# Feed-forward up step: one matmul of 512 columns on the high weights in place of two of 256

**Profile.** The page is one execution under the profiler, slowest core; times in us unless marked ns, Lnnn a source line. Parts: engine busy times, 40 slices in busy tenths (PEclk is TensorE's granted clock), DMA queues, the critical chain, the costliest instruction groups (busy, mean ns, idle before and its releaser), DMA issues.

```text
span 4080.6 us, 49577 instructions
## 1 busy us (share of the span) xinstructions
PE 3626.7 (89%) x21340; PEld 3005.8 (74%) x21340; DVE 1922.8 (47%) x3052; ACT 1432.2 (35%) x2472; POOL 129.0 (3%) x167
## 2 busy tenths in 40 slices
PE   7988989795998988578798999997998989899898
PEld 6976979653797966377597987894565979756697
DVE  4524555404455544533455533552334777703476
ACT  3423444411344422110244433441442545412354
POOL 0000000000000000021000000001001000000000
PEclk9987999897998988576798997998999999999899
DMA  6542545445454523621454542532003545422253
GB/s 221 187 119 75 186 157 186 128 130 170 142 186 153 186 89 105 206 73 62 155 186 153 186 134 71 181 124 62 17 24 114 195 136 186 165 83 73 72 181 110
DMA packets 444712, 547.72 MB, mean 134 GB/s; under 512 B 54311, under 2 KB 386716, under 8 KB 444364
## 3 DMA queue, kind: packets, MB, share of 16 engines
q1 hardware_dynamic: 443692, 542.45, 41.0%
q0 software_dynamic: 800, 2.10, 0.2%
HBM read 542.41 MB, written 2.10 MB: 133 GB/s over the span
## 4 chain that ended last, share of the span: by engine, by line
PE 84%; DVE 9%; ACT 4%; POOL 2%; issue 1%; DMA 1%; SPq 0%; POOLq 0%; DVEq 0%; ACTq 0%
PE ps L184 17%; PE ps L185 17%; PE ps L186 16%; PE ps L176 16%; PE ps L194 3%; PE ps L272 3%; PE ps L947 3%; PE ps L404 1%; PE ps L1496 1%; PE ps L1123 1%; POOL small L453 1%; PE ps L2328 1%; POOL junk L2064 1%; PE ps L1266 1%; ACT junk L494 1%
## 5 line engine op out<-in xcount | busy, mean ns | idle before, releaser
L184 PE MATMUL ps<-a 128*128 128x256 f32 (+1 forms) x4840 | 1488.7, 308 | 51.1 <-DVE a L543 35.0
L185 PE MATMUL ps<-a 128*128 128x256 f32 (+1 forms) x4840 | 1486.2, 307 | 0.0
L186 PE MATMUL ps<-a 128*128 128x256 f32 (+1 forms) x4840 | 1482.9, 306 | 0.0
L674 DVE TENSOR_TENSOR a<-ring,a 128x1024 fp32r<-128x1024 f32 x726 | 847.5, 1221 | 401.2 <-ACT a L668 401.2
L184 PEld LDWEIGHTS ps<-a 128*128 128x128 f32 x4840 | 936.1, 193 | 100.4 <-issue 22.1
L186 PEld LDWEIGHTS ps<-a 128*128 128x128 f32 x4840 | 934.7, 193 | 40.2
L185 PEld LDWEIGHTS ps<-a 128*128 128x128 f32 x4840 | 936.2, 193 | 37.9
L668 ACT ACTIVATE a<-ring 128x1024 fp32r<-128x1024 f32 x726 | 715.4, 1047 | 365.8 <-PE ps L186 226.5
L765 ACT ACTIVATE tmp<-ps 128x256 f32<-128x256 f32 x176 | 67.4, 383 | 518.1 <-PE ps L186 518.1
L771 DVE TENSOR_TENSOR a<-tmp,ps 128x256 f32<-128x256 f32 x176 | 74.1, 421 | 309.1 <-ACT tmp L765 309.1
L176 PE MATMUL ps<-ring,xt 128*128 128x512 f32 (+1 forms) x512 | 209.7, 570 | 4.3 <-ACT xt L1057 2.9
(11 more groups left out here) (306 smaller groups left out, 3245.2 us busy)
## 6 DMA issues: line engine op xcount, KB each, us to landing
ring<-in_ffn_w_in_dram SPq DMA_DIRECT2D x242, 1024.0 KB, 6.7
ring<-in_ffn_w_out_dram SPq DMA_DIRECT2D x121, 1024.0 KB, 5.0
ring<-in_ada_w_dram SPq DMA_DIRECT2D x48, 1024.0 KB, 6.1
ring<-in_gla_w_in_dram SPq DMA_DIRECT2D x12, 1024.0 KB, 5.5
ring<-in_rwkv_w_rkv_dram SPq DMA_DIRECT2D x12, 1024.0 KB, 5.0
ring<-in_na_w_qkv_dram SPq DMA_DIRECT2D x12, 1024.0 KB, 5.2
ring<-in_swa_w_qkv_dram SPq DMA_DIRECT2D x10, 1024.0 KB, 5.1
ring<-in_swa_w_o_dram SPq DMA_DIRECT2D x8, 1024.0 KB, 5.0
```

The costliest lines, as they stand in the source:

```text
L184: pe.x.matmul(out, lh, rh, start=start and i == 0, stop=False)
L185: pe.x.matmul(out, lh, rl, start=False, stop=False)
L186: ins = pe.x.matmul(out, ll, rh, start=False, stop=stop and i == n - 1)
L674: dve.x.tensor_tensor(lo, raw, hi.bitcast(F32), SUB).then_inc(*K.s.dve.up("lo", name, f, j))
```

**Timings so far.**

- time, median of 3 runs: 4062.94 us (4056.75 to 4069.78)
- the profiled execution: its time, its span: 4082.44 us, 4080.6 us
- busy: PE, PEld (weight loads): 3626.7 us (89%), 3005.8 us (74%)
- busy: DVE (VectorE), ACT (ScalarE): 1922.8 us (47%), 1432.2 us (35%)
- the chain that ended last: PE, DVE, ACT: 84%, 9%, 4%
- of it the three matmuls of `mm3` (L184, L185, L186): 17%, 17%, 16%
- granted TensorE clock, mean over the span: 0.911 of full speed
- HBM read: 542.41 MB

**Computes.**

```python
def swiglu(x, w_in, w_out):                       # x (256, 1024), all in float32
    gate, up = jnp.split(x @ w_in, 2, axis=-1)    # w_in (1024, 5632)
    return (jax.nn.silu(gate) * up) @ w_out       # w_out (2816, 1024)

def conv_ffn(h, w_in, conv_w, conv_b, w_out):
    u = h @ w_in
    u = conv_general_dilated(u, conv_w, ...) + conv_b   # three taps over positions, per channel
    a, g = jnp.split(u, 2, axis=-1)
    return (jax.nn.silu(g) * a) @ w_out
```

**Change tried.** For each of the eight slices of the contraction, the high weights meet both parts of x in one matmul of 512 columns (high x into the first half of a bank, low x into the second), and the low weights meet high x in one of 256 columns into the first half. Gate and up part now take a bank each, in two turns of two banks. ScalarE copies the second halves to SBUF and VectorE adds the first halves to them; silu, gate product and the taps of the convolution read that sum from SBUF.

```diff
+def up_bank(K, j, n):
+    return K.ps[:, 2 * (j % 2) + n, :]
+
+def pe_up(pe, bank, wh, wl, x2):
+    for k in range(8):
+        pe.x.matmul(bank, wh[:, k, :], x2[:, :, k, :], start=k == 0, stop=False)
+        ins = pe.x.matmul(bank[:, 0:T], wl[:, k, :], x2[:, 0, k, :], start=False, stop=k == 7)
+    return ins
+
+def halves_of(K, j):
+    banks = K.ps[:, 2 * (j % 2):2 * (j % 2) + 2, :].rearrange("p n (h t) -> p n h t", t=T)
+    return banks[:, :, 0, :], banks[:, :, 1, :]
+
+def act_low(K, act, f, j):
+    s = K.s
+    act.wait_ge(*s.pe.at("up", "u", f, j))
+    if j >= 2:
+        act.wait_ge(*s.dve.at("h", f, j - 2))
+    act.x.activation(v3(K.gu[j % 2], T), halves_of(K, j)[1], AF.Copy).then_inc(*s.act.up("low", f, j))
+
+def dve_sum(K, dve, f, j):
+    s, gu = K.s, v3(K.gu[j % 2], T)
+    dve.wait_ge(*s.act.at("low", f, j))
+    dve.x.tensor_tensor(gu, gu, halves_of(K, j)[0], ADD).then_inc(*s.dve.up("sum", f, j))
...
 def pe_core(K, pe, f):
-        if j >= 4:
-            pe.wait_ge(*s.dve.at("h", f, j - 4))
+        if j >= 2:
+            pe.wait_ge(*s.dve.at("sum", f, j - 2))
...
-            mm3(pe, bank[:, n * T:(n + 1) * T], [((wh[:, k, :], wl[:, k, :]), (xh[:, k, :], xl[:, k, :])) for k in range(8)]
-                ).then_inc(*s.pe.up("up", name, f, j))
+            pe_up(pe, up_bank(K, j, n), wh, wl, x2).then_inc(*s.pe.up("up", name, f, j))
...
 def act_silu(K, act, f, j):
-    act.wait_ge(*s.pe.at("up", "u", f, j))
-    if j >= 3:
-        act.wait_ge(*s.dve.at("h", f, j - 3))
-    act.x.activation(K.sg[j % 3], K.ps[:, j % 4, 0:T], AF.Silu).then_inc(*s.act.up("silu", f, j))
+    g = K.gu[j % 2][:, 0:T]
+    act_low(K, act, f, j)
+    act.wait_ge(*s.dve.at("sum", f, j))
+    act.x.activation(g, g, AF.Silu).then_inc(*s.act.up("silu", f, j))
 
 def dve_gate(K, dve, f, j):
+    dve_sum(K, dve, f, j)
     dve.wait_ge(*s.act.at("silu", f, j))
-    dve.x.tensor_tensor(K.ffn[f].ht[j % 2], K.sg[j % 3], K.ps[:, j % 4, T:2 * T], MULT).then_inc(*s.dve.up("h", f, j))
+    dve.x.tensor_tensor(K.ffn[f].ht[j % 2], gu[:, 0:T], gu[:, T:2 * T], MULT).then_inc(*s.dve.up("h", f, j))
...
 def act_taps(K, act, f, j):
-    act.wait_ge(*s.pe.at("up", "u", f, j))
-    if j >= 2:
-        act.wait_ge(*s.dve.at("h", f, j - 2))
+    act_low(K, act, f, j)
+    act.wait_ge(*s.dve.at("sum", f, j))
...
-        act.x.activation(c[:, cs], K.ps[:, j % 4, cs], AF.Identity, scale=tap(K, M, n, j, 1),
+        act.x.activation(c[:, cs], K.gu[j % 2][:, cs], AF.Identity, scale=tap(K, M, n, j, 1),
...
 def dve_taps(K, dve, f, j):
+    dve_sum(K, dve, f, j)
...
-        u, o = K.ps[:, j % 4, n * T:(n + 1) * T], c[:, n * T:(n + 1) * T]
+        u, o = K.gu[j % 2][:, n * T:(n + 1) * T], c[:, n * T:(n + 1) * T]
...
 def ffn_memory(K, f, w_in, w_out):
-    c.xs = [v3(K.arena(2048, F32R), T) for _ in range(2)]
+    c.x2 = K.arena(4096, F32R).rearrange("p (n k t) -> p n k t", n=2, t=T)
+    c.xs = [c.x2[:, n] for n in range(2)]
```

More of the change, by code:

```diff
@@ L697, in pe_down @@
     ins.then_inc(*s.pe.up("down", f, j, t))
+def up_bank(K, j, n):
[18 more added lines that the diff above has]
+    dve.x.tensor_tensor(gu, gu, halves_of(K, j)[0], ADD).then_inc(*s.dve.up("sum", f, j))
 def pe_core(K, pe, f):
-    s, (xh, xl) = K.s, K.ffn[f].xs
+    s, x2 = K.s, K.ffn[f].x2
     for j in range(NF):
-        bank = K.ps[:, j % 4, :]
         if j == 0:
             pe.wait_ge(*s.dve.at("xl", f, "all"))
-        if j >= 4:
-            pe.wait_ge(*s.dve.at("h", f, j - 4))
+        if j >= 2:
+            pe.wait_ge(*s.dve.at("sum", f, j - 2))
         for n, name in enumerate("gu"):
@@ L761, in act_silu @@
     s = K.s
-    act.wait_ge(*s.pe.at("up", "u", f, j))
-    if j >= 3:
-        act.wait_ge(*s.dve.at("h", f, j - 3))
-    act.x.activation(K.sg[j % 3], K.ps[:, j % 4, 0:T], AF.Silu).then_inc(*s.act.up("silu", f, j))
+    g = K.gu[j % 2][:, 0:T]
+    act_low(K, act, f, j)
+    act.wait_ge(*s.dve.at("sum", f, j))
+    act.x.activation(g, g, AF.Silu).then_inc(*s.act.up("silu", f, j))
 def dve_gate(K, dve, f, j):
-    s = K.s
+    s, gu = K.s, K.gu[j % 2]
+    dve_sum(K, dve, f, j)
     dve.wait_ge(*s.act.at("silu", f, j))
-    dve.x.tensor_tensor(K.ffn[f].ht[j % 2], K.sg[j % 3], K.ps[:, j % 4, T:2 * T], MULT).then_inc(*s.dve.up("h", f, j))
+    dve.x.tensor_tensor(K.ffn[f].ht[j % 2], gu[:, 0:T], gu[:, T:2 * T], MULT).then_inc(*s.dve.up("h", f, j))
 def down_ready(K, f):
@@ L2128, in conv_memory @@
     M.f, M.i, M.part, M.tag, M.tiles = f, i, part, ("f", f), (2 * part, 2 * part + 1)
-    M.ca = [K.tmp[:, 0, n * 512:(n + 1) * 512] for n in range(2)]
+    M.ca = [K.tmp[:, 1, n * 512:(n + 1) * 512] for n in range(2)]
     K.conv[f] = M
@@ L2732, in program @@
         K.tmp = v3(sb("tmp", 2 * D), D)
-        K.sg = [K.tmp[:, 0, n * T:(n + 1) * T] for n in range(3)]
+        K.gu = [K.tmp[:, 0, n * 512:(n + 1) * 512] for n in range(2)]
         K.gb = v3(sb("gb", 2 * D), D)
```

**Estimate beforehand.** The prediction took TensorE to bound the feed-forward steps: 4063 us less 43 us on matmuls plus 15 us at network ends made 4035 us, set to 4033 us for a little more per-instruction saving, range 4016 to 4052 us.

**Outcome.** Slower: a run takes 2.1% more time than it did.

The changed kernel takes 4146.85 us (median of 4 runs, 4144.85 to 4151.44) against 4063.68 us before: a ratio of 1.0207, 95% interval 1.0192 to 1.0223. It is 83 us slower where 30 us faster was forecast.

What follows compares the result with a forecast made beforehand.

Steps and rivals of the forecast that it cites:

- TensorE sets the pace of a step and waits for no one.: Feed-forward step, read from the first network: TensorE runs back to back, VectorE's last weight split ending 3.65 us early.
- The added work hides inside a network, since down runs one step late and the banks are wanted later.: Inside networks: 1.4 us more before the split h hides; the bank pair is read some 6 us before wanted again.
- A 512-column matmul saves 11 ns on two of 256, 43 us in all.: Up matmuls: 229 ns replaces a pair's 239.6 ns, 16 times a step, 22 steps, 11 networks; all on the path.
- Each network's end grows by 1.4 us.: Last down matmuls of each network: the wait for the split h lengthens by 1.4 us, 11 times, 15 us.
- The sum: 43 us saved by the matmuls, less 15 us at the ends.: Whole kernel: 4063 - 43 + 15 = 4035 us, put at 4033 us for a little more per-instruction saving.
- The strongest way to the other side: Up matmuls: two stretches of x stream no faster than two matmuls, giving 4078 us; slower by over 0.3% had 0.07.
- 583 and 690 ns assumed: Added to every step: 583 ns for ScalarE's 128x512 copy from PSUM, 690 ns for VectorE's addition of that size.

**Why the prediction was wrong.**

The main cause: in the three convolution networks the added addition, and the taps that wait for it, make a step of the chain that goes back and forth between ScalarE and VectorE 9.52 us long, where TensorE needs 8.39 us. Those networks went from 582.8 to 658.1 us, 75 us, and this is the loss: the medians lie 83 us apart, the two profiled executions 64 us, and in these everything else was 11 us shorter. It was shown from both sides. With the new matmuls kept and the copy and addition left out in the convolution networks (which leaves out the product of high weights and low x there), the step fell to 8.39 us and the kernel took 4070.2 us against 4075.1 us before on the same chip. With the old matmuls and the copy and addition kept there, the step stayed at 9.52 us and the kernel took 4146.4 us. Of the two new instructions it is the one on VectorE that counts: with the copy alone the step was 8.38 us, with the addition alone 9.51 us.

Point by point:

- *TensorE sets the pace of a step and waits for no one.* True in the plain networks (8.50 us a step before, 8.39 after, no gap inside). This was read from the first network, where the last weight split ended 3.65 us before TensorE wanted it, and carried over to all eleven: that is the step that failed. A convolution network has a longer chain on ScalarE and VectorE (taps, four tap additions, silu, product). The trace of before shows its own length where it does not wait for TensorE, in the first steps of such a network (VectorE; L674 the three weight splits that open a step, L2212 the first tap addition):

```profile
3160.09 3.50 DVE L674 TENSOR_TENSOR a<-ring,a 128x1024 fp32r<-128x1024 f32 x3 [0.52 <-ACT a L668]
3163.50 0.48 DVE L2212 SCALAR_TENSOR_TENSOR tmp<-ps,cols,tmp 128x255 f32<-128x255 f32 x1
...
3167.75 3.50 DVE L674 TENSOR_TENSOR a<-ring,a 128x1024 fp32r<-128x1024 f32 x3 [0.52 <-ACT a L668]
```

  7.66 us: the tap addition follows the splits with no wait, where it later waits 0.75 us for taps held up by TensorE. So there were 8.50 - 7.66 = 0.84 us to spare, and the change adds 1.85 us from the start of the new addition to the first tap addition: 7.66 + 1.85 = 9.51 us, and 9.52 us were measured. The length and the room were in the profile before; VectorE's busy share (71% of a convolution network, 137.7 of 193.7 us) does not show it, since most of the rest is waits for ScalarE in turn.

- *The added work hides inside a network, since down runs one step late and the banks are wanted later.* It hides in the plain networks. In the others TensorE stops ahead of every down step for the low part of `h`: 66 waits of 63.0 us in all, where before each network had one, of 3.5 us at its end.

- *A 512-column matmul saves 11 ns on two of 256, 43 us in all.* The up part went from 5.75 to 5.64 us, so 7 ns are saved per pair, not 11. A pair of 512 and 256 columns takes 5.64 us / 16 = 352.5 ns; the sum of the two kinds from the uniform stretches was 229 + 120 = 349 ns. Laying the two parts of x side by side did not change it. The Trainium skill, page "TensorE: Matmul & The Clock Gate", section "Back-to-back issue gap", gives N / 2.4 + 2.5 ns at full clock for a matmul alone, which is 109 and 216 ns, and about 131 ns at 512 columns in a stream of weight loads and matmuls. The traces here agree with neither: with a weight load for every matmul they show 120 and 229 ns from start to start, and the measurement decides.

- *Each network's end grows by 1.4 us.* Right in the plain networks: from the thirtieth matmul before the last to the last it is 7.5 us before and 8.9 us after, in seven of the eight. In the convolution networks it is 12.1 to 13.1 us before and 15.2 to 16.0 us after, so there an end grows by about 3 to 4 us.

- *The sum: 43 us saved by the matmuls, less 15 us at the ends.* Even with the loss in the convolution networks taken away the 30 us that were forecast would not have come: with the change made in the plain networks alone the kernel took 4073.6 against 4075.1 us, a ratio of 0.9997 (0.9982 to 1.0011). In a plain network 22 steps save 0.11 us each, 2.5 us, of which the end takes 1.4 us. Over eight networks that leaves 9 us. The profiles before and after show 4 us, with 39.0 us at half the clock inside these networks where there were 28.4 us before; at half speed that loses, by estimate, about 5 us.

- *The strongest way to the other side* was put into TensorE's reading of x from two stretches: nothing saved, the ends lost, 4078 us. It was the wrong engine: the side that was lengthened, not the side that was shortened, decided.

The copy and the addition were priced well (592 and 687 ns measured, 583 and 690 ns assumed). The Trainium skill, page "VectorE: DVE Perf Modes", section "The TRN2 errata — SBUF-src ops pay a fixed extra latency per instruction", gives (N + 151) / 0.96 ns for an fp32 addition, 691 ns for 512 columns, and the trace agrees (687 ns, with one operand in PSUM). The price of the instruction was not the price of the change: in the chain it cost 0.68 us for itself and 1.16 us for the taps, which the chain of before, where TensorE does not hold it up, makes while the weight splits run.

**What to carry to other kernels.**

Before work is moved from the engine that sets the pace to two others, read the length of one round on those two in every stage that the change touches, with the waits for each other in it, and set it against the first engine's step; the busy shares did not show it here (71% on VectorE, with 0.84 us of 8.50 us to spare). A stage that shares the code but has a longer chain must be priced by itself. And where such a round sets the pace, an instruction added behind a long one in an engine's fixed order costs the whole way from there to its consumer, here 1.85 us for an addition of 0.68 us. Whether the addition would hide at another place in that order was not tried.

**What the runs showed of the hardware.**

A merged matmul of 512 columns saves only 7 ns on two of 256 with a weight load each (the up part of a step, with 16 such merges, went from 5.75 to 5.64 us). And a short wait at a network's end was sometimes followed by half the clock. The first network's end after (TensorE's timeline, L184 and L185 being down matmuls and L764 the low part of `h`; then the stretch with its granted clock ahead of the DMA share), the clock being full up to the wait:

```profile
216.12 0.50 PE L184 MATMUL ps<-a 128*128 128x512 f32 x1 [1.84 <-DVE a L764]
...
217.63 0.62 PE L184 MATMUL ps<-a 128*128 128x512 f32 x1
218.05 0.63 PE L185 MATMUL ps<-a 128*128 128x512 f32 x1
```

```profile
217.00:222.00 5.00, 5.00 (x17) 3.93 (x16) 3.07 (x6) 2.21 (x7) 0.55 (x1) 0.66 0.16 27
```

And the same place before, with a wait of 0.45 us (L733 being the low part of `h` there):

```profile
217.96 0.50 PE L184 MATMUL ps<-a 128*128 128x512 f32 x1 [0.45 <-DVE a L733]
```

```profile
217.00:223.00 6.00, 5.55 (x25) 4.23 (x24) 2.88 (x7) 1.81 (x6) 0.55 (x1) 1.00 0.80 129
```

After the wait of 1.84 us matmuls of 512 columns start 0.42 us apart in place of 0.23 for some 3.4 us (the granted clock falls from 2.4 to 1.2 GHz and comes back), and this end takes 10.5 us for its last thirty matmuls. In the other seven plain networks, with the same wait, they take 8.9 us, so the same wait does not bring it each time: over the seven profiled kernels with the change in the plain networks it came at 3 of 56 such ends.
